# Input segments two to four and the norm rows loaded behind the first five weight tiles, their transposes behind the first norm, tap diagonals kept in H

**Profiler page.** One profiled execution on the slowest core, in us unless ns is written; L12 is line 12 of the kernel. 1 busy time (PEld: TensorE's weight loads), 2 busy tenths in 40 slices (PEclk: granted clock), 3 DMA queues, 4 the chain that ended last, 5 costly groups with the idle time before them and its releaser, 6 DMA issues.

```text
span 2888.7 us, 48197 instructions; the slowest of 8 cores (2872.9 to 2888.7 us)
## 1 busy us (share of the span) xinstructions
PE 2801.5 (97%) x14770; PEld 1334.6 (46%) x14770; DVE 1849.1 (64%) x4174; ACT 1245.3 (43%) x2012; POOL 591.1 (20%) x1058
## 2 busy tenths in 40 slices
PE   6799999999999999999999999999999999999997
PEld 2444444444444444444444444444444444444443
DVE  2646564676666776767666776667766676667436
ACT  4444535363523645245452554425444254533111
POOL 4343314211111121211211121111111111111000
PEclk9999999999999999999999999999999999999999
DMA  9869898976666765755757566666666566566642
GB/s 205 111 87 155 122 138 131 142 120 95 97 97 103 111 95 88 107 92 98 108 84 113 89 100 100 97 107 97 92 104 98 100 95 105 89 103 107 113 73 73
DMA packets 283505, 306.28 MB, mean 106 GB/s; under 512 B 12120, under 2 KB 274936, under 8 KB 283256
## 3 DMA queue, kind: packets, MB, share of 16 engines
q0 software_dynamic: 272512, 269.04, 63.3%
q1 hardware_dynamic: 10496, 34.09, 4.2%
q10 hardware_dynamic: 248, 0.08, 0.0%
HBM read 563.56 MB, written 8.65 MB: 198 GB/s over the span
## 4 chain that ended last, share of the span: by engine, by line
PE 89%; DMA 5%; DVE 2%; issue 2%; ACT 1%; POOL 0%; another core or an unknown queue 0%; DVEq 0%; ACTq 0%; POOLq 0%; SPq 0%
PE PS L999 29%; PE PS L1009 29%; PE PS L895 14%; PE PS L982 7%; PE PS L937 3%; DMA MR<-w_in 3%; PE PS L991 2%; DMA FR<-w_ff 1%; PE PS L879 1%; DMA GW<-w_in 1%; PE PS L925 1%; PE PS L918 0%; PE PS L965 0%; PE PS L955 0%; PE PS L956 0%
## 5 line engine op out<-in xcount | busy, mean ns | idle before, releaser
L999 PE MATMUL PS<-XB,FR 128*128 128x512 bf16 x4096 | 919.0, 379 | 2.2 <-DMA FR<-w_ff 2.1
L1009 PE MATMUL PS<-FR,H 128*128 128x512 bf16 x4032 | 909.4, 380 | 6.7 <-DVE H L1377 2.8
L999 PEld LDWEIGHTS PS<-XB,FR 128*128 128x128 bf16 x4096 | 396.6, 98 | 464.8 <-issue 6.8
L1009 PEld LDWEIGHTS PS<-FR,H 128*128 128x128 bf16 x4032 | 389.4, 98 | 459.9 <-issue 15.3
L1149 ACT ACTIVATE H<-PS 128x512 bf16<-128x512 f32 x512 | 294.5, 595 | 465.4 <-PE PS L999 465.1
L895 PE MATMUL PS<-XB,MR 128*128 128x512 bf16 x1984 | 465.2, 383 | 10.6 <-DMA MR<-w_in 10.2
L1377 DVE TENSOR_TENSOR H<-H 128x512 bf16<-128x512 bf16 x388 | 165.0, 426 | 382.3 <-ACT H L1149 376.4
L1390 DVE TENSOR_TENSOR XF<-XF,PS 128x512 f32<-128x512 f32 x384 | 256.2, 684 | 139.9 <-PE PS L1009 139.0
L895 PEld LDWEIGHTS PS<-XB,MR 128*128 128x128 bf16 x1984 | 187.6, 98 | 225.2 <-issue 22.7
L1037 ACT ACTIVATE XH<-XF 128x1024 bf16<-128x1024 f32 x112 | 118.5, 1058 | 340.4 <-DVE XF L1371 339.7
L676 POOL DMA_DIRECT2D FR<-w_ff x143 | 129.2, 904 | 597.5 <-PE PS L999 293.2
(11 more groups left out here) (145 smaller groups left out, 2808.8 us busy)
## 6 DMA issues: line engine op xcount, KB each, us to landing
FR<-w_ff POOLq DMA_DIRECT2D x143, 1024.0 KB, 10.5
MR<-w_in POOLq DMA_DIRECT2D x77, 1024.0 KB, 10.2
MR<-w_out POOLq DMA_DIRECT2D x32, 1024.0 KB, 10.8
XF<-x SPq DMA_DIRECT2D x16, 512.0 KB, 16.1
LNG<-ln_g SPq DMA_DIRECT2D x16, 512.0 KB, 6.4
LNB<-ln_b SPq DMA_DIRECT2D x16, 512.0 KB, 8.1
y<-XF SPq DMA_DIRECT2D x16, 512.0 KB, 3.1
FR<-w_in POOLq DMA_DIRECT2D x3, 1024.0 KB, 50.7
```

Of the source, the lines that this page charges most:

```text
L999: ins = e.matmul(ps[:, :], lhsT=W[:, k, (j % 4) * 128:(j % 4 + 1) * 128], rhs=XB[:, k, tok], start=k == 0, stop=k == 7)
L1009: ins = e.matmul(ps[:, :], lhsT=H[:, j, p:p + 128], rhs=W[:, j, :], start=j == 0, stop=j == 7)
```

**Starting point.**

| what | value |
|---|---|
| time, median of 3 runs | 2893.07 us |
| the profiled execution's own time | 2890.5 us |
| its span, slowest core | 2888.7 us |
| spans of the eight cores | 2872.9 to 2888.7 us |
| TensorE busy | 2801.5 us (97%) |
| VectorE busy | 1849.1 us (64%) |
| ScalarE busy | 1245.3 us (43%) |
| GpSimd busy | 591.1 us (20%) |
| TensorE busy from 300 to 2800 us | 2483.5 us |

**Computes.**

```python
def hybrid_mixer(x, w_in, b_gate, w_conv, hn_g, w_pool, pool_scale, w_out):
    u = x @ w_in
    qk = jax.nn.silu(causal_conv(u[..., OFF_Q:OFF_V], w_conv))   # 4 taps per channel
    q, k = heads of qk; v = u[..., OFF_V:OFF_G]
    gates = u[..., OFF_G:OFF_O] + b_gate                         # 4 input, 4 forget gates
    h = mlstm_chunkwise(q, k, v, i_pre, f_pre)
    h = per_head_norm(h) * hn_g
    y_m = sigmoid(u[..., OFF_O:OFF_P]) * h
    y_p = multiscale_pool(u[..., OFF_P:D_IN], w_pool, pool_scale)
    return jnp.concatenate([y_m, y_p], axis=-1) @ w_out

def reference(x, ...):
    for l in range(4):
        mix = hybrid_mixer(x, ...)
        x = layer_norm(ALPHA * x + mix, ln1_g[l], ln1_b[l])
        x = layer_norm(ALPHA * x + jnp.square(jax.nn.relu(x @ w_ff1[l])) @ w_ff2[l], ln2_g[l], ln2_b[l])
    return x
```

**Change tried.** The first norm's transposes of segments 2 and 3 (counted from 0) are placed behind the mixer and norm of segment 0. The synchronous queue loads input segment 1 and the norm rows after the v tile has landed, and segments 2 and 3 after the last v projection of segment 0; before, all of these were issued behind the first gate store. In the first segment the o projection precedes the gate, the pool map follows its pool by one step, and the gate steps gt1 to gt3 stand later. GpSimd makes the constants before it issues the weight tiles from q on, and makes the tap diagonals of layer 0 once, into the half of H that the MLP does not use yet, for segments 0 and 1; segments 2 and 3 make them in DG as before. The constants of the schedule's own time model change with it.

```diff
-DVE_FROM = 1
+DVE_FROM = 4
 GT_AT = (1, 2, 4)
-X_AT = (6.0, 46.0, 56.0, 66.0)
+GT_FIRST = (3, 4, 6)
+X_AT = (6.0, 60.0, 105.0, 113.0)
-M_AT = (15.0, 20.0, 32.0, 38.0, 26.0)
+M_AT = (20.0, 26.5, 40.0, 46.5, 33.5)
...
     first = (l, s) == (0, 0)
-    add(("gate", 0), ("o", 0), ("o", 1), ("o", 2), ("o", 3), ("proj", 0), ("proj", 1), ("gt0", 0))
+    os = [("o", c) for c in range(4)]
+    add(*(os + [("gate", 0)] if first else [("gate", 0)] + os))
+    add(("proj", 0), ("proj", 1), ("gt0", 0))
     for t in range(8):
         if 0 < t < 7:
             add(("proj", t + 1))
-        if l < DVE_FROM:
+        if l * 4 + s < DVE_FROM:
             add(("conv", t))
         else:
             add(("dconv", t), ("silu", t))
-        if t in GT_AT:
-            add(("gt%d" % (GT_AT.index(t) + 1), 0))
-        if first and t % 2 == 0:
+        at = GT_FIRST if first else GT_AT
+        if t in at:
+            add(("gt%d" % (at.index(t) + 1), 0))
+        if first and t % 2 == 1:
             add(("pool", t // 2))
-        if first and t % 2 == 1:
-            add(("pmap", t // 2))
+            if t > 1:
+                add(("pmap", t // 2 - 1))
     add(("ktr", 0), ("v", 0), ("s", 0))
-    if not first:
-        add(("pool", 0))
+    add(("pmap", 3) if first else ("pool", 0))
...
-    for s in range(NSEG):
+    order = [(l, s) for l in range(L) for s in range(NSEG)]
+    for s in (0, 1):
         norm1 += norm_stream(0, 0, s, False)
-    order = [(l, s) for l in range(L) for s in range(NSEG)]
     for l, s in order:
         mixer += mixer_stream(l, s)
         norm1 += norm_stream(1, l, s, False)
+        if (l, s) == (0, 0):
+            for later in (2, 3):
+                norm1 += norm_stream(0, 0, later, False)
...
+        def dg_of(g, t):
+
+            return H[:, t, SEG:2 * SEG].rearrange("p (a c) -> p a c", c=128) if g < 2 else DG[t % 2]
+
+        def dg_made(g, t):
+            return (t + 1, 8)[g] if g < 2 else (g - 1) * 8 + t + 1
...
+            def make_dg(g, t):
+                for j in range(4):
+                    c = (g // 4) * 32 + j * 8 + t
+                    ins = e.tensor_scalar(out=dg_of(g, t)[:, j, :], in0=IDENTB[:, :], scalar1=WCVT[:, c:c + 1], scalar2=None, op0=ALU.mult)
+                ins.then_inc(pool_dg, 1)
+
             fill_m(0)
             fill_gw(0)
-            fill_m(1)
-            fill_wp(0)
-            for nm in (4, 2, 3):
-                fill_m(nm)
-            nm = 5
             e.memset(ONESR[:], 1.0).then_inc(consts_made, 1)
...
             q.wait_ge(consts_made, 22)
+            fill_m(1)
+            fill_wp(0)
+            for nm in (4, 2, 3):
+                fill_m(nm)
+            nm = 5
             for kind, l, s, i, b, banks, sq in steps:
                 g = l * 4 + s
-                if kind == "gate":
+                if (kind, g, i) == ("o", 0, 0):
+                    q.wait_ge(params_made, 3)
+                    for t in range(4):
+                        make_dg(0, t)
+                elif kind == "gate":
...
-                    if l < DVE_FROM:
-                        for j in range(4):
-                            c = l * 32 + j * 8 + t
-                            ins = e.tensor_scalar(out=DG[t % 2][:, j, :], in0=IDENTB[:, :], scalar1=WCVT[:, c:c + 1], scalar2=None, op0=ALU.mult)
-                        ins.then_inc(pool_dg, 1)
+                    if g == 0 and t < 4:
+                        make_dg(0, t + 4)
+                    elif 1 < g < DVE_FROM:
+                        make_dg(g, t)
...
-                    if g == 0:
-                        for xs in range(1, NSEG):
-                            load_x(xs)
-                        q.wait_ge(consts_made, 22)
-                        load_g(0)
-                        load_b(0)
+                elif (kind, g, i) == ("v", 0, 0):
+
+                    q.wait_ge(f_landed[m_slot(3)[1]], 16)
+                    load_x(1)
+                    q.wait_ge(consts_made, 22)
+                    load_g(0)
+                    load_b(0)
+                elif (kind, g, i) == ("outp", 0, 0):
+                    done(q, "v", 0, 0, 3)
+                    load_x(2)
+                    load_x(3)
...
-                    q.wait_ge(pool_dg, g * 8 + i + 1)
+                    q.wait_ge(pool_dg, dg_made(g, i))
                     for j in range(4):
-                        ins = e.matmul(ps[:, :], lhsT=DG[i % 2][:, j, :], rhs=UQ[i % 2][:, j:j + 512], start=j == 0, stop=j == 3)
+                        ins = e.matmul(ps[:, :], lhsT=dg_of(g, i)[:, j, :], rhs=UQ[i % 2][:, j:j + 512], start=j == 0, stop=j == 3)
...
+                    if p:
+                        done(q, "conv", 0, 1, 7)
                     h = H[:, j, p:p + 512]
                     e.activation(out=h, in_=ps[:, :], func=AF.Relu).then_inc(act_hr, 1)
...
-            q.wait_ge(consts_made, 22)
             for kind, l, s, i, b, banks, sq in steps:
                 g = l * 4 + s
                 if kind == "cast0":
...
+                    if s > 1:
+                        done(q, "tr1", 0, 0, 3)
                     e.tensor_copy(out=XH[n % 2][:, :], in_=XF[:, n, :]).then_inc(dve_xh0, 1)
```

More of the change, by code:

```diff
@@ L145, in parts @@
     if k == "o":
-        return [("ACT", 1.9 if i == 0 else 0.6, ["PE"], 1)]
+        return [("ACT", 1.9 if i == 0 else 0.6, ["PE"], 1)] + ([("POOL", 9.8, [], 0)] if (l, s, i) == (0, 0, 0) else [])
     if k == "gt0":
@@ L158, in parts @@
         return [("ACT", 0.7, ["PE"], 1)]
-    if k == "proj" and l >= DVE_FROM:
+    if k == "proj" and l * 4 + s >= DVE_FROM:
         last = [("dconv", l, s, i - 2, "DVE")] if i >= 2 else []
@@ L166, in parts @@
     if k == "proj":
-        return [("POOL", 2.9, [("conv", l, s, i - 2, "PE")] if i >= 2 else [], 0),
+        return [("POOL", 2.9 if l * 4 + s > 1 or ((l, s) == (0, 0) and i < 4) else 0.4, [("conv", l, s, i - 2, "PE")] if i >= 2 else [], 0),
                 ("ACT", 0.6, ["PE"] + ([("conv", l, s, i - 2, "PE")] if i >= 2 else []), 1), ("POOL", 0.25, ["ACT"], 0)]
@@ L196, in parts @@
         n = s * 4 + i - 2
-        return [("DVE", 1.1, [("tr0", 0, n // 4, n % 4, "PE")] if n >= 0 else [], 0)]
+        deps = [("tr0", 0, n // 4, n % 4, "PE")] if n >= 0 else []
+        return [("DVE", 1.1, deps + [("tr1", 0, 0, 3, "PE")] if s > 1 else deps, 0)]
     if k in ("tr0", "tr1", "tr2"):
@@ L207, in needs @@
     k, l, s, i = x.kind, x.l, x.s, x.i
-    if k == "gate":
+    if k in ("gate", "o"):
         return [("tr2", l - 1, s, 3, "ACT") if l else ("tr0", 0, s, 3, "ACT")]
@@ L218, in needs @@
     if k == "conv":
-        return [("proj", l, s, i, "ACT"), ("proj", l, s, i, "DG")]
+        dg = {0: ("o", 0, 0, 0, "POOL") if i < 4 else ("proj", 0, 0, i - 4, "POOL"), 1: ("proj", 0, 0, 3, "POOL")}
+        return [("proj", l, s, i, "ACT"), dg.get(l * 4 + s, ("proj", l, s, i, "DG"))]
     if k in ("ktr", "s"):
-        return [("conv" if l < DVE_FROM else "silu", l, s, 7, "ACT")]
+        return [("conv" if l * 4 + s < DVE_FROM else "silu", l, s, 7, "ACT")]
     if k == "oo":
@@ L303, in schedule @@
     free = dict.fromkeys(("PE", "ACT", "DVE", "POOL", "SP", "DMA"), 0.0)
+    free["DMA"] = M_AT[3]
     bank_free = [0.0] * 8
@@ L641, in uq_read @@
             pl, ps_ = (l, s) if i >= 2 else prior(l, s)
-            if pl < DVE_FROM:
+            if pl * 4 + ps_ < DVE_FROM:
                 done(q, "conv", pl, ps_, (i - 2) % 8)
             else:
-                q.wait_ge(dve_cv, 3 * ((pl * 4 + ps_) * 8 + (i - 2) % 8 - 32 * DVE_FROM) + 3)
+                q.wait_ge(dve_cv, 3 * ((pl * 4 + ps_) * 8 + (i - 2) % 8 - 8 * DVE_FROM) + 3)
         def prior(l, s):
@@ L865, in pe_program @@
                 tok = slice(s * SEG, (s + 1) * SEG)
-                if kind == "gate" and g == 0:
+                if kind == "o" and g == 0 and i == 0:
                     q.wait_ge(prm_landed, 16 * 4)
@@ L881, in pe_program @@
                 elif kind in ("o", "pool", "proj"):
+                    xb_in(q, l, s)
                     if kind == "o":
@@ L889, in pe_program @@
                         W, h = use_m(g, "q" if i < 4 else "k"), i % 4
-                        if l < DVE_FROM:
+                        if l * 4 + s < DVE_FROM:
                             ps = bank(banks[0], act_uq, g * 8 + i + 1)
                         else:
-                            ps = bank(banks[0], act_ca, g * 8 + i + 1 - 32 * DVE_FROM)
+                            ps = bank(banks[0], act_ca, g * 8 + i + 1 - 8 * DVE_FROM)
                     for k in range(8):
@@ L1033, in act_program @@
                             done(q, "tr%d" % w, pl, ps_, (n - 1) % 4)
-                        else:
+                        if n == 0:
+                            done(q, "tr0", 0, 1 if w == 1 else 3, 3)
+                        elif n == 4 and w == 1:
                             done(q, "tr0", 0, 3, 3)
@@ L1091, in act_program @@
                     e.activation(out=UQ[i % 2][:, 3:515], in_=ps[:, :], func=AF.Identity).then_inc(act_uq, 1)
```

(17 more changed lines are left out.)

**After the run.** Change in run time: -0.23%.

The changed kernel takes 2886.16 us against 2892.8 us, a ratio of 0.9977 with a 95% interval of 0.9968 to 0.9985. By the ratio that is a gain of 6.7 us (4.3 to 9.3 us), where 17 us were forecast; the time lies inside the range that was forecast. The profiled run's slowest core has a span of 2885.1 us; the eight cores run from 2869.9 to 2885.1 us. Cores differ by more than the effect, so marks in the text are medians of the eight cores where no core is named.

What follows compares the result with a forecast made beforehand. It took TensorE to bound the kernel after 300 us. Savings of about 18.5 us, plus about 3 us for the clock, less 5 us for late loads, gave net about 17 us: 2876 us, range 2861 to 2892 us.

Steps and rivals of the forecast that it cites:

- The gate weights' 3.0 us go: First segment, o projection ahead of the gate: TensorE's 3.0 us wait goes, about 1.5 us may return for the o tile.
- The waits add up to 18.5 us: TensorE's waits in the first 200 us: the separate savings were summed to about 18.5 us.
- The pool difference's 6.1 us nearly go: First segment's pool maps: the 6.1 us wait should nearly go, because each map follows its pool by a step.
- The k tile gives 5 us: Projection tiles in FR: of 6.0 us, 5 us go, as three input segments no longer load beside the k tile.
- The casts of later segments give 3.2 us: TensorE's 13.5 us on casts: 3.2 us move behind the first norm and go; 10.3 us await the first input and stay.
- The masked scores give 2 us: Masked scores, which cost 5.1 us while VectorE was also casting: 2 us counted as gain.
- A shorter low-clock stretch gives 3 us: Low-clock stretch such as 50 to 60 us, at granted clock 0.80: shortening it may add about 3 us.
- The late input loads take 5 us back: Two input segments load about when the next segment's weights are wanted, so the MR wait may grow: 5 us taken back.
- The gain is carried to the end: After the first 200 us: all of the net 17 us reaches the end, since TensorE is bound from there on.

**Why the prediction was half right.**

Faster was right, and the time lay in the range, but 17 us were forecast and 6.7 us (4.3 to 9.3 us) measured.

**The main cause.** The waits that the change removes did go, but two other limits stood close behind them. One is the first segment's gate: with the o projections ahead of it, its matmuls start at 28.2 instead of 19.8 us, its values return from memory later, and ScalarE, which works in program order, stands idle for 8.88 us ahead of the forget gates (core 4; 1.73 us in the kernel before). TensorE's wait for ScalarE's q evictions, which the first 182 us of the kernel before do not have on any core, now has a median of 8.9 us. The other is the DMA stream: the second segment's first weight tile, that of the o projection, lands at 119.9 us, behind the third MLP tile in the same queue and beside two input segments. With the gate put first again, segment one ended 6.4 us sooner, yet that tile still landed at 119.7 us, and the kernel took 2886.27 us, a ratio to the kernel before of 0.997 (0.9946 to 0.9994), where the changed kernel's is 0.9977. With the gate first and the MLP tile also issued behind the second segment's first two tiles, the o tile landed at 112.1 us and the kernel took 2878.57 us, a ratio of 0.9954 (0.9936 to 0.9973). So of the missing 10 us these two together hold 5 to 7 (6.7 us by the ratios, 5 by the medians of the runs). The MLP tile alone, with the gate late, was not tried; there the o tile takes 11.5 us from issue to landing against 10.4 in the kernel before, so my estimate from these two is about 1 us. Nor was the gate first tried with the input loads early, which would take the loads from beside the MLP tiles instead of the MLP tile from ahead of the o tile.

**Step by step.**

- *The gate weights' 3.0 us go, and 1.5 us return as a wait for the o tile.* This is the step that failed. It priced the swap by the wait that it removes, and not by what the gate starts: a store, a load and a step that holds ScalarE. The 3.0 us went, 2.2 us returned for the o tile (core 4), and 8.9 us came with the late gate. Mending this step alone gave nothing, as the gate put first again shows; the next step failed with it.
- *The waits add up to 18.5 us.* They do not. TensorE's named waits in the first 182 us sum to 44.1 us before and 42.7 us after. Taking one away shows the next: with the map order alone put into the kernel before, the wait for the pool difference fell from 7.5 to 1.0 us, those for casts, projection tiles, gate values and tap diagonals rose together by about 12 us (medians), and the ratio of 0.9985 (0.9967 to 1.0003) is no sure gain.
- *The pool difference's 6.1 us nearly go.* Right: 1.4 us are left. With the late gate the new map order is needed for the gain: with the old order put back in the changed kernel, that wait was 16.5 us and the kernel's ratio to the one before was 1.0019 in place of 0.9977, which is 12 us more (0.0042 of 2893).
- *The k tile gives 5 us, from a row of 6.0 us.* The tile does land 8.7 us sooner, at 44.1 us, and the wait is gone, but the wait for projection tiles in FR had a median over the cores of 3.0 us, from 0.0 to 6.0; the 6.0 us were the slowest core's. Nor was the new place of the loads needed for it: with the loads put back, the k tile landed at 46.2 us, since the late gate delays them anyway, and TensorE waited for no such tile.
- *The casts of later segments give 3.2 us, and the 10.3 us of the first transpose stay, since it needs the first input.* Both misread: TensorE's wait for casts is 12.9 us before and 13.0 us after in the median. On the slowest core of the kernel before, 2.2 of the 3.2 us were the first segment's own transposes, at 12.7 and 15.4 us, and 1.0 us came from later segments. And what released the first cast on core 4 was not the input, which landed at 5.8 us, but GpSimd's constants, at 9.49 us; the changed kernel drops that wait. So the first transpose starts at 5.86 instead of 10.33 us, but now each of the first four waits for its rows of x, and the o tile lands only at about 18.5 us.
- *The masked scores give 2 us.* They gave nothing: 5.1 us before and after.
- *A shorter low-clock stretch gives 3 us.* It moved: on the slowest core the granted clock is 0.65 from 40 to 50 us, behind the new wait, and 0.84 from 50 to 60 us. Over the first 182 us it is 0.93 to 0.95 on the eight cores before and 0.92 to 0.95 after. The stretch was not on every core either: on core 4 of the kernel before the clock is 1.00 from 30 to 70 us.
- *The late input loads take 5 us back.* In the changed kernel the wait for MR tiles went from 3.1 to 6.0 us in the median, of which 2.2 us belong to the first o tile (core 4). The size was fair, the meaning was not: it is a floor that swallows any further gain ahead of it.
- *The gain is carried to the end.* It was: 3.5 us of lead at 177 us, 3.9 us at the end, by the medians of the traces.

On the DMA stream, the page "DMA: Bandwidth & Descriptors" of the Trainium skill, section "Queues, rings and completion order", says that each DMA engine goes in turn between the queues that have work for it, a packet at a time. The trace fits it, though it shows no single packets: with the gate first, while eight input loads of SyncE's queue were under way, the second and third MLP tiles in GpSimd's queue landed 16.7 and 11.9 us after the tile ahead of them, against 6.3 us each in the kernel before, where those loads were done. So the third, which also stood behind the second, took 31 us from issue to landing (82.4 to 113.4 us), and 11.3 us in the kernel before (98.4 to 109.7 us).

**What to carry to other kernels.**

Before a wait is counted as gain, look at what stands right behind it: the next step in program order on every engine that evicts, and the landing time of the next tile on the same DMA queue. When a small producer such as a gate is moved back, price its whole round trip, and the engine that will stand at its result. When a stage ends sooner and the next one does not, compare the issue and the landing of the transfer between them: here one that was issued earlier and landed no earlier stood behind a tile that was not yet wanted, and moving that tile out of its way was the remedy.

**What was not expected of the hardware.**

A transfer's place in the stream counted for more than its time of issue: the second segment's o tile was issued at 108.4 us in the changed kernel and at 102.0 us with the gate first, and landed at 119.9 and 119.7 us. Without the MLP tile ahead of it, it was issued at 101.7 and landed at 112.1 us (medians of eight cores).
